# Waiting for the second place's gathers between the halves of its gate and up weights, and moving the slot tables behind later places' weights

**Profile.** The page is one execution under the profiler, slowest core; times in us unless marked ns, Lnnn a source line. Parts: engine busy times, 40 slices in busy tenths (PEclk is TensorE's granted clock), DMA queues, the critical chain, the costliest instruction groups (busy, mean ns, idle before and its releaser), DMA issues.

```text
span 3136.0 us, 56000 instructions
## 1 busy us (share of the span) xinstructions
PE 3068.7 (98%) x18204; PEld 2186.8 (70%) x18204; DVE 1564.5 (50%) x4620; ACT 604.1 (19%) x1902; POOL 1051.1 (34%) x1250
## 2 busy tenths in 40 slices
PE   9999999999899999999999999999998999999998
PEld 4545544555699999888754455445556999998886
DVE  5688888877422222211156878888774222222111
ACT  1222222222211111111112222222221111111111
POOL 1232132133255556422201221321332555564322
PEclk9999999999999999999999999999999999999999
DMA  8755656642689999999855556566526899999996
GB/s 311 266 188 220 236 186 233 230 178 93 258 287 308 317 317 354 341 350 352 308 219 201 191 215 237 187 231 231 180 93 266 282 310 314 318 352 343 347 354 216
DMA packets 248192, 817.18 MB, mean 261 GB/s; under 512 B 68016, under 2 KB 121264, under 8 KB 188720
## 3 DMA queue, kind: packets, MB, share of 16 engines
q1 hardware_dynamic: 201776, 735.73, 63.2%
q0 software_dynamic: 46112, 77.70, 10.7%
HBM read 718.87 MB, written 95.56 MB: 260 GB/s over the span
## 4 chain that ended last, share of the span: by engine, by line
PE 70%; DVE 17%; DVEq 5%; issue 4%; DMA 2%; ACT 1%; POOL 0%; SPq 0%; ACTq 0%; POOLq 0%
PE bank L1992 30%; PE bank L1692 9%; PE bank L2032 9%; PE bank L1758 6%; PE bank L2022 6%; PE bank L1663 4%; PE bank L1617 1%; DVE newton L1121 1%; DVE newton L1123 1%; PE bank L1891 1%; DVE arena L1148 1%; DVE newton L1125 1%; DVEq L1195 1%; DVE wts L1253 1%; DVE newton L1111 1%
## 5 line engine op out<-in xcount | busy, mean ns | idle before, releaser
L1992 PEld LDWEIGHTS bank<-arena,wts 128*128 128x128 f32 x8192 | 986.9, 191 | 22.1 <-issue 22.1
L1992 PE MATMUL bank<-arena,wts 128*128 128x128 f32 (+7 forms) x8192 | 991.0, 283 | 7.9 <-DVE arena L1571 7.1
L1692 PE MATMUL bank<-wts 128*128 128x512 f32 x1056 | 477.2, 599 | 1.9 <-DMA wts<-wt 0.8
L1594 DVE TENSOR_TENSOR arena<-arena,bank 128x128 f32<-128x128 f32 (+6 forms) x64 | 19.2, 299 | 903.0 <-ACT arena L1082 903.0
L1758 PE MATMUL bank<-wts,arena 128*128 128x512 f32 x1024 | 456.1, 598 | 1.6 <-ACT arena L1020 1.6
L822 POOL DMA_INDIRECT arena<-hrows,arena x288 | 290.7, 1010 | 167.6 <-issue 153.1
L1692 PEld LDWEIGHTS bank<-wts 128*128 128x128 f32 x1056 | 192.1, 190 | 217.9 <-issue 207.2
L1758 PEld LDWEIGHTS bank<-wts,arena 128*128 128x128 f32 x1024 | 189.2, 190 | 215.4 <-issue 212.8
L718 POOL TENSOR_TENSOR arena<-arena 128x256 f32<-128x256 f32 x32 | 23.1, 722 | 813.9 <-DVEq L1349 813.9
L847 POOL DMA_INDIRECT out<-arena x176 | 275.3, 1564 | 54.1 <-issue 52.1
L2032 PE MATMUL bank<-arena,wts 128*128 128x135 f32 (+6 forms) x2176 | 280.0, 289 | 0.0
(11 more groups left out here) (259 smaller groups left out, 3318.2 us busy)
## 6 DMA issues: line engine op xcount, KB each, us to landing
wts<-in_w_gate SPq DMA_DIRECT2D x128, 1024.0 KB, 8.6
wts<-in_w_up SPq DMA_DIRECT2D x128, 1024.0 KB, 10.7
wts<-in_w_down SPq DMA_DIRECT2D x128, 1024.0 KB, 17.4
wts<-wt SPq DMA_DIRECT2D x96, 1024.0 KB, 6.9
wts<-in_w_in SPq DMA_DIRECT2D x88, 1024.0 KB, 7.1
hrows<-arena SPq DMA_DIRECT2D x36, 512.0 KB, 3.9
out<-arena SPq DMA_DIRECT2D x36, 512.0 KB, 3.6
wt<-arena SPq DMA_DIRECT2D x16, 1024.0 KB, 4.1
```

Source lines behind the costliest of these rows:

```text
L1692: i = mm(bIP[j in (1, 3, 6)][:, :], own[:, d], ring[k % SLOTS][:, d], start=(d == 0 and j in (0, 1, 3)), stop=(d == 3), skip_group_check=True)
L1992: return mm(gu_at(f, k, w), lhs, xT[:, d, 0:w], start=start, stop=(d == DC - 1), skip_group_check=True)
```

**Starting point.**

| what | value |
|---|---|
| median of three runs | 3134.55 us |
| profiled execution: its own time, its span | 3137.78 us, 3136.0 us |
| TensorE busy, share of the span | 3068.7 us, 98% |
| VectorE, GpSimd, ScalarE busy | 50%, 34%, 19% |
| DMA, mean over the span | 261 GB/s |
| six weight transfers of the second place issued, layer 0 | 829.88 to 833.3 us |
| DMA share, rate, 838 to 847 us | 1.02, 399 GB/s |
| granted TensorE clock, 838 to 847 and 851 to 871 us | 1.00, 0.92 |
| gate and up products of the second place, layers 0 and 1 | 20.15 and 19.89 us |

**Reference program.**

```python
def moe_ffn(h, router_w, router_b, w_gate, w_up, w_down):
    scores = jax.nn.sigmoid(jnp.dot(hf, router_w))
    ...
    flat_e = e_idx.reshape(-1)                 # two experts of each token
    order = jnp.argsort(flat_e)
    xs = hf[order // TOP_K]                    # rows gathered by expert
    a = lax.ragged_dot(xs, w_gate, sizes)      # 1024 -> 512
    u = lax.ragged_dot(xs, w_up, sizes)        # 1024 -> 512
    ys = lax.ragged_dot(jax.nn.silu(a) * u, w_down, sizes)   # 512 -> 1024
    ...
# each layer
x = x + jnp.einsum('bse,ed->bsd', mix, w_out[l])
x = x + moe_ffn(rms_norm(x, norm_ffn[l]), router_w, router_b, w_gate[l], w_up[l], w_down[l])
```

**Patch.** The loader of a place's weights is split into one for the gate and up groups and one for the down weights. For the second place SyncE issues group 0, waits until all gathers of that place have landed, and then issues group 1 and the down weights. In places from the third on, SyncE issues the place's gate and up weights first, then the next place's slot table, then (after the wait for the buffer) the down weights; before, the table came first.

```diff
-                def load_weights(i, b, n=None):
-
-                    for g in range(2):
+                def load_hidden(i, b, groups=(0, 1)):
+
+                    for g in groups:
                         for k, w in enumerate((w_gate, w_up)):
                             src = w[bass.ds(l, 1), bass.ds(i, 1), :, :].rearrange("o u (p d) f -> p (o u d) f", d=DC)
                             e.dma_start(wexp[:, b, g, k * 2048:(k + 1) * 2048].rearrange("p (d f) -> p d f", d=4),
                                         src[:, 4 * g:4 * g + 4, :]).then_inc(w_full[g][b], 16)
+
+                def load_down(i, b, n=None):
+
                     if n is not None:
                         wait_alone(e, down_done, n + 1)
                     for k in range(2):
...
+                def load_weights(i, b, n=None):
+
+                    load_hidden(i, b)
+                    load_down(i, b, n)
+
...
                 load_table(1, e.snap(second * STRIDE), tab_full[1])
-                load_weights(second, 1, h0 * 2 + 1)
+                load_hidden(second, 1, (0,))
+                wait_alone(e, gathered[1], h0 * LANE_GATHERS[1] + GATHERS[1] * 16)
+                load_hidden(second, 1, (1,))
+                load_down(second, 1, h0 * 2 + 1)
                 load_table0(e.snap(e.value_load(chosen[0:1, 0:1], min_val=0, max_val=NE - 1) * STRIDE))
...
-                        if i < NE - 1:
-                            following = e.value_load(order[0:1, i + 1:i + 2], min_val=0, max_val=NE - 1)
-                            load_table(i + 1, e.snap(following * STRIDE + r * WIDTHS[i + 1]), tab_full[(i + 1) % 4])
+                        def next_table():
+
+                            if i < NE - 1:
+                                following = e.value_load(order[0:1, i + 1:i + 2], min_val=0, max_val=NE - 1)
+                                load_table(i + 1, e.snap(following * STRIDE + r * WIDTHS[i + 1]), tab_full[(i + 1) % 4])
+
                         if i == 1:
                             with e.If(r > 0):
                                 load_weights(e.value_load(order[0:1, 1:2], min_val=0, max_val=NE - 1), b, n)
+                            next_table()
                         else:
-                            load_weights(e.value_load(order[0:1, i:i + 1], min_val=0, max_val=NE - 1), b, n)
+                            mine = e.value_load(order[0:1, i:i + 1], min_val=0, max_val=NE - 1)
+                            load_hidden(mine, b)
+                            next_table()
+                            load_down(mine, b, n)
```

**Predicted.** The prediction took TensorE, busy for 98% of the span, to bound the kernel. From 3134.55 us it took off at most 10.6 us of gain and added 2 us of new waiting: 3126 us, range 3123.2 to 3131.

**Outcome.** Run time went up by 4.1%.

The changed kernel took 3262.1 us (median of 8 runs, 3256.53 to 3268.64) against 3134.47 us before: a ratio of 1.0406, 95% interval 1.0395 to 1.0417. It is 128 us slower; 8 us faster was forecast.

A forecast was written before the change was run, and what follows sets the result against it.

The forecast's parts named there:

- the second place's idle stretch: TensorE before the second place: 3.37 us (layer 0) and 3.69 us (layer 1) idle; nearly all 7.06 us was to go.
- The slower products after the gap: Second place's products: 20.15 us and 19.89 us expected to become 18.24 us without the gap, worth 3.56 us together.
- the third place's table would land some 4 us later: Third place's slot table, landed at 852.20 before, waits behind group 1 and the down weights; expected some 4 us later.
- The new wait at the third place: Allowance for new waiting at the third place: 0.5 to 1.5 us per layer, 2 us in all.
- the tables have tens of microseconds to spare, and the moved order is worth nothing: Later places: slot tables have tens of microseconds to spare, so issuing weights before the table was given no effect.
- The strongest way to the other side: Third table slips 11.6 us, rows 3.2 us after that place's old start, about 3143 us; slower by over 0.2%: 0.08.

**Why the prediction was wrong.**

The main cause: putting the gate and up weights of later places ahead of the slot table let those weights start as soon as their buffer was free, before GpSimd's scatter-adds of an earlier place (the indirect transfers that add its results into the output) had landed. GpSimd waits for that landing before it fetches the next rows. From place 4 to place 17 of layer 0 (places are counted from 0, so the second place is place 1) this wait grew from 6.3 to 9.8 us on average and GpSimd's loop from 24.3 to 27.8 us a place, where TensorE needs 23.7. TensorE waited 94.8 us for rows (7.1 before) and lost 32 us more on products that run slower behind idle stretches. With the old order back and only the wait at the second place kept, the kernel took 3125.96 us instead of 3262.1; with the old loads at the second place and only the new order kept, 3149.81 us, both beside 3132.9 us for the kernel before.

- That the second place's idle stretch is the gathers' landing amid 6 MB of weights, and that waiting before group 1 frees it, was right. The rows were ready at 844.60 (843.04 + 1.56), before TensorE had finished the first place. The size was off: instead of zero, 1.55 to 1.89 us of idle remain in front of the second place, which the profile gives to no wait. In the program the read of the round count and the entry into the loop lie there; that these cost it was not tested. The slower products after the gap went as forecast with the wait alone, 20.15 and 19.89 to 18.48 us in both layers; in the changed kernel only in layer 0, for in layer 1 they took 20.16 us behind 1.89 us of idle. With the wait alone the kernel gained 6.9 us of the 8 to 8.5 foreseen.
- That the third place's table would land some 4 us later was right in kind: it was read at 856.32 instead of 852.20, which is 6.2 us later when counted from the issue of the second place's table (825.82 and 827.88). The new wait at the third place was 0.8 us in layer 0 and none in layer 1, where 0.5 to 1.5 us in each were allowed.
- The step that failed is "the tables have tens of microseconds to spare, and the moved order is worth nothing". It asked only who waits for the table, and there its answer holds: with every table a place earlier the kernel was just as slow, 3263.25 us. It did not ask what the table's issue did to the transfers behind it. Four small table transfers held SyncE 3.4 us in the kernel before, and 9 to 11 us in places 3 to 5 with the wait alone, so that the weights started just behind the landing of the scatter-adds (904.14 behind 903.23; 905.92 behind 904.34). With the weights first, they started at 895.14, before the last scatter-add had been issued, and the landing was seen at 912.82. Over the 34 turns of GpSimd's loop with five or six scatter-adds, the weights started 5.0 to 14.4 us before the end of the last one's issue in all 34 with the change and in none before it, and the median wait for the landing was 10.0 us against 6.1.
- The rows of before held the warning and were read as harmless: GpSimd was busy 34% of the span, but in wide places it issued its scatter-adds with 0.3 us of idle in front of them and then waited 4.5 to 8.6 us for their landing, place after place. It was not idle but in a loop of 24.3 us beside a TensorE that needed 23.7, and kept up only by the lead with which it began.
- The strongest way to the other side that was named, the third place's table slipping by 11.6 us, did not happen; its 3143 us was the right sign from another mechanism. Its working does not come out either: with the 3.8 us of slack that it counts on, such a slip brings the rows 7.8 us after the old start and not 3.2.

How the two parts add: the wait is worth 7 us of gain, the order 17 us of loss, and together they lose 128. The wait starts TensorE's second place earlier while GpSimd's third table comes later, so GpSimd enters the loop with less of a lead. From its reading of place 4's table to TensorE's products of that place, in layer 0, it is 31.5 us in the kernel before, 31.3 with the order alone, 25.6 with the wait alone (929.97 - 904.34) and 17.6 with both. Where TensorE waited in the changed kernel, this stretch was about 18 us. So the order alone left some 13 us, the wait alone some 7, and both together nothing. This is read from the four traces; no run changed the lead alone. That the weights' early start does it is borne out by holding them until the scatter-adds have landed (3174.86 us, no wait for rows in places 3 to 13 of layer 0), by the run with every table a place earlier, in which the wait for the landing went from 6.16 to 9.92 us when the weights caught up with the scatter-adds, and by one wait of 14.19 us when they came 0.6 us behind them, with the order alone. That the down weights go out late behind the table was ruled out: with the table put behind them the kernel took 3281.89 us.

DMA activity says the same. Busy time by stretch, the kernel with the wait alone (us; PE, PEld, DVE, ACT, POOL busy; granted clock; DMA share; GB/s):

```profile
900.00:903.00 3.00, 3.00 (x23) 3.00 (x22) 0.19 (x1) 0.00 (x0) 0.00 (x0) 1.00 1.03 233
903.00:906.00 3.00, 3.00 (x23) 3.00 (x22) 1.73 (x3) 1.21 (x3) 0.20 (x1) 1.00 0.10 3
```

The changed kernel, in the turn whose landing is seen at 912.82:

```profile
903.00:906.00 3.00, 3.00 (x23) 3.00 (x22) 1.91 (x3) 0.82 (x3) 0.00 (x0) 1.00 1.08 373
906.00:909.00 3.00, 3.00 (x24) 3.00 (x23) 0.00 (x0) 1.68 (x5) 0.00 (x0) 1.00 1.06 365
909.00:912.00 3.00, 3.00 (x24) 3.00 (x23) 0.00 (x0) 0.00 (x0) 0.00 (x0) 1.00 0.60 117
```

With the old order the DMA engines go quiet (0.10) as the scatter-adds land, seen at 904.34; with the new one they are full until 909, and GpSimd goes on at 912.82. In both the landing comes when the traffic ebbs.

The Trainium skill, page "DMA: Bandwidth & Descriptors", section "Queues, rings and completion order", says that each DMA engine takes turns between the queues that have work for it. That agrees with scatter-adds that land later while the weight queue is full (10.32 against 7.31 us), but no run here splits the delay between the engines and the memory.

Left open: why one meeting costs more than another (with the wait alone, weights 0.3 us behind the last scatter-add led to a wait of 7.31 us, not of 14); what the 42 us are that remain when the weights are held (3174.86 against 3132.5 us); and what holds GpSimd at the first gather behind the scatter-adds when the semaphore wait for their landing is moved away (3236.23 us, held 9.28 us all the same). So a proof by removal that the landing is the link is missing.

**What to carry to other kernels.**

Before moving a small transfer out of the way of large ones, look at what its issue delays: a queue that stalls on it can be the brake that keeps the large ones from meeting another engine's traffic. Judge an engine by the length of its loop against the pace of the engine that it feeds, waits for its own transfers included, and by the lead that it has, not by its busy share: 34% busy was here a loop of 24.3 us beside a pace of 23.7. Time the two halves of a change apart; here one gained 7 us, the other lost 17, and together they lost 128.

**What was not expected of the hardware.**

- Four table transfers of about 1 KB took SyncE 1.7 us to issue into a quiet queue, and often 9 to 21 us shortly behind queued weights; the four large weight transfers ahead of them were issued in under 2 us (866.72 to 868.54 in the changed kernel) and held nothing up at once.
- The wait for the landing of a place's five or six scatter-adds ranged from 2.75 to 14.19 us over the runs; its median was 6.1 us before the change and 10.0 us in the changed kernel, where the weights started before the end of their issue.
- With the semaphore wait for the landing moved behind the gathers, GpSimd's first indirect transfer behind an address computation still stood 6.5 to 13.1 us in the wide places while earlier scatter-adds were under way, though the only semaphore wait left in front of it was for VectorE's transposes two places earlier.
